# Key and value projections of a fused attention layer: one PSUM accumulation per output, or eight rounds summed in SBUF

## The diff under test

- The contraction of c_kv, k_s, v_s and k_pe is cut into eight rounds of two tiles. A round is eight jobs (four of k_s and v_s, one of k_pe, three of c_kv); each sums its two tiles in one of three pairs of PSUM banks, and VectorE adds the pair to sums in SBUF (`k_raw`, `v_f`, `kpe_acc`, `ckv`), which in round 0 it sets with the bias. A job stands at about two for three units of the stream (`job_step`), from the 47th on one for three units.
- Shift, scale and gate chunks have 256 columns. A round of the stream is 4 units of shift, one of k_s and v_s, one of c_kv, 4 of scale; seven of the eight gate chunks stand among the `mg` chunks. The stream has 302 units.
- The weights of k_pe leave the stream and lie whole in SBUF. Split weights have four slots, high parts of the tokens three rounds of slots (`HS`), low parts overwrite x.
- x is one tensor, loaded first; its squares are summed over tiles on TensorE with the matrix of ones (32 matmuls for 2), ahead of the stream. VectorE multiplies by rstd before the modulation is known (`xn`), ScalarE applies shift and scale (`h`), VectorE takes the low part; GpSimd keeps only its part of the weights' split.
- 16 small constant loads become 7; two biases are held at a time.
- The attention's stages stand from the last job's step `_e` on, in another spacing.

```diff
+MC = 256
...
+ROUNDS = KT // 2
 STREAM = []
-for _n in range(4):
-    if _n > 1:
-        STREAM += [("ckv", 0, 2 * _n - 3)]
-    STREAM += [("shift", _n, a) for a in range(8)]
-    if _n:
-        STREAM += [("ckv", 0, 2 * _n - 2)]
-    STREAM += [("scale", _n, a) for a in range(8)]
-for _n in range(3):
-    STREAM += [("ckv", 0, 5 + _n)] + [("gate", _n, a) for a in range(8) if _n < 2]
-STREAM += [("cq", 0, a) for a in range(2)] + [("kpe", 0, 0)] + [("cq", 0, a) for a in range(2, 8)]
-for _n in range(8):
-    STREAM += [("ks", 0, _n) if _n < 4 else ("vs", 0, _n - 4)]
-    STREAM += [(("gb", "ga")[_n // 4], _n // 2 % 2, 4 * (_n % 2) + a) for a in range(4)]
-    if 4 <= _n < 7:
-        STREAM += [("uq", _n - 4, a) for a in range(2)]
-for _kind, _chunks, _units in (("qs", range(2), 8), ("mg", range(8), 8), ("wb", range(4), 4), ("wa", range(4), 4),
-                               ("wo", range(4), 8)):
-    for c in _chunks:
-        STREAM += [(_kind, c, a) for a in range(_units)]
-        if _kind == "mg" and c in (3, 6):
-            STREAM += [("gate", 2 + (c > 3), a) for a in range(8)]
+for _m in range(ROUNDS):
+    STREAM += run_of("shift", _m, 4) + [("ksv", 0, _m), ("ckv", 0, _m)] + run_of("scale", _m, 4)
+STREAM += run_of("gate", 0, 4) + run_of("cq", 0, 8) + run_of("gb", 0, 8) + run_of("gb", 1, 8) + run_of("qs", 0, 8) + run_of("qs", 1, 8)
+STREAM += run_of("ga", 0, 8) + run_of("uq", 0, 2) + run_of("ga", 1, 4) + run_of("uq", 1, 2) + run_of("ga", 1, 8, 4) + run_of("uq", 2, 2)
+for _c in range(8):
+    STREAM += run_of("mg", _c, 8) + run_of("gate", _c, 4 * (_c > 0))
+for _kind, _n in (("wb", 4), ("wa", 4), ("wo", 8)):
+    for _c in range(4):
+        STREAM += run_of(_kind, _c, _n)
 U_END = len(STREAM)
+assert U_END % 2 == 0
...
+JOBS = 8
+KPE_JOB, CKV_JOB = 4, 5
+N_JOBS = ROUNDS * JOBS
+JOB0 = 11
+def job_step(j):
+    lead = min(j, 46)
+    return JOB0 + lead + lead // 2 + 3 * (j - lead)
...
+plan(1, "rstd")
+for _k in range(6):
+    plan(1, "xn", _k)
...
+for _m in range(ROUNDS):
+    for _k in (2 * _m, 2 * _m + 1):
+        _s = last_unit("scale", _m) + (_m > 0) + (_m > 2)
+        plan(_s, "h", _k)
+        plan(_s, "h_lo", _k, dve=_m > 0)
+        if _k + 6 < KT:
+            plan(_s + 2, "xn", _k + 6)
+    for _kind, _free in (("ksv", KPE_JOB - 1), ("ckv", JOBS - 1)):
+        _u = AT[_kind, 0, _m]
+        plan(_u + 1 if _m < 2 else max(_u - 2, job_step(JOBS * (_m - 2) + _free) + 2), "split", _u)
+plan(6, "kpe_w")
+plan(14, "consts")
+for _j in range(N_JOBS):
+    plan(job_step(_j), "job", _j, dve=1)
+_e = job_step(N_JOBS - 1)
+for _t in range(KB_MLA):
+    plan(_e, "ckv_out", _t, act=2)
+plan(_e + 1, "ks_rope", 0, dve=1)
+plan(_e + 2, "ks_rope", 1, dve=1)
+plan(_e + 2, "kpe_half")
...
+S0_AT = _e + 13
...
-            def ckv_piece(i):
...
+            def job(j):
+                m, i, b = j // JOBS, j % JOBS, job_banks(j)
+                if j >= 3:
+                    pe.wait_ge(kv_out, j - 2)
+                else:
+                    pe.wait_ge(x_root, 2)
                 if i == 0:
...
+                    wait_split(pe, AT["ksv", 0, m])
+                elif i == KPE_JOB:
+                    pe.wait_ge(kpe_w_ready, 1)
+                elif i == CKV_JOB:
+                    wait_split(pe, AT["ckv", 0, m])
+                wk = split_of(AT["ksv" if i < KPE_JOB else "ckv", 0, m])
+                for kk in range(2):
+                    if i == 0:
+                        pe.wait_ge(h_lo, 2 * m + kk + 1)
+                    h = (hi[:, m % HS, kk, :], lo[:, 2 * m + kk, :])
+                    if i < KPE_JOB:
+                        col = kk * N + i * P
+                        for half in range(2):
+                            rows = slice(WIN0 + half * HALF, WIN0 + half * HALF + HALF)
+                            for n, (x_part, w_part) in enumerate(PASS):
+                                ins_ = mm(ps[:, b + half, 0:HALF], wk[:, w_part, col:col + P], h[x_part][:, rows],
+                                          start=kk == 0 and n == 0, stop=kk == 1 and n == 2)
+                    elif i == KPE_JOB:
+                        both = kpe_w[:, 2 * m + kk, :, :].rearrange("p l n -> p (l n)")
+                        for n in range(2):
+                            for half, rows in enumerate((slice(0, N), slice(N, TOK))):
+                                ins_ = mm(two_banks(b)[:, rows], both, h[n][:, rows], start=kk == 0 and n == 0, stop=kk == 1 and n == 1)
+                    else:
+                        for t in range(2):
+                            rows = slice((2 * (i - CKV_JOB) + t) * P, (2 * (i - CKV_JOB) + t) * P + P)
+                            for n, (x_part, w_part) in enumerate(PASS):
+                                ins_ = mm(ps[:, b + t, :], h[x_part][:, rows], wk[:, w_part, kk * N:kk * N + N],
+                                          start=kk == 0 and n == 0, stop=kk == 1 and n == 2)
+                ins_.then_inc(kv_full, 1)
...
+            pe.wait_ge(const_made, 1)
+            for k in range(KT):
+                pe.wait_ge(squared, k + 1)
+                mm(ps[:, 0, :], ones[:, :], sq[:, k % 2, 0:N], start=k == 0, stop=k == KT - 1)
+                mm(ps[:, 1, 0:CTX], ones[:, :], sq[:, k % 2, N:TOK], start=k == 0, stop=k == KT - 1).then_inc(sq_summed, 1)
...
+                    elif stage == "xn":
+                        dve.wait_ge(x_rstd, 3)
+                        tt(x[:, i, :], x[:, i, :], rstd[:, :], ALU.mult).then_inc(x_normed, 1)
...
+                    elif stage == "job":
+                        dst, src = job_out(i)
+                        dve.wait_ge(kv_full, i + 1)
+                        if i >= JOBS:
+                            dve.wait_ge(kv_out, i - JOBS + 1)
+                            tt(dst, src, dst, ALU.add).then_inc(kv_out, 1)
+                        elif i >= CKV_JOB:
+                            dve.wait_ge(const_in, 5 * 16)
+                            tt(dst, src, kv_bias.unsqueeze(1).broadcast_to([P, 2, RANK]), ALU.add).then_inc(kv_out, 1)
+                        else:
+                            dve.wait_ge(small_in, 16)
+                            col = (i + 1) % 5
+                            ts(dst, src, bias_F[:, col:col + 1], None, ALU.add).then_inc(kv_out, 1)
...
+                        m = i // 2
+                        act.wait_ge(x_normed, i + 1)
+                        act.wait_ge(scale_ready, m + 1)
+                        if m >= HS:
+                            act.wait_ge(kv_full, JOBS * (m - HS + 1))
+                        for cols, v in ((slice(0, SEQ), 0), (slice(SEQ, TOK), 1)):
+                            n = edge(act.activation(x[:, i, cols], x[:, i, cols], ACT.Identity, bias=shift[:, i, v:v + 1], scale=scale1[:, i, v:v + 1]))
+                        act.wait_ge(scalar_step, n)
+                        act.copy(own[:, i, :], x[:, i, OWN0:OWN0 + OWN])
+                        act.copy(hi[:, m % HS, i % 2, :], x[:, i, :]).then_inc(h_hi, 1)
```

More of the change, by code:

```diff
@@ L43 @@
 WIN = OWN + 2 * WINDOW
-REST = P
-MAIN = TOK - REST
-CTX0 = SEQ - REST
+WIN0 = SEQ - WIN
+OWN0 = WIN0 + WINDOW
 KEYS = WIN + CTX
+HALF = KEYS // 2
 N = 512
+MC = 256
 UNIT = 1024
@@ L53, with run_of @@
 KB_SWA = 5
+def run_of(kind, c, n, first=0):
+    return [(kind, c, a) for a in range(first, n)]
+ROUNDS = KT // 2
 STREAM = []
-for _n in range(4):
-    if _n > 1:
-        STREAM += [("ckv", 0, 2 * _n - 3)]
-    STREAM += [("shift", _n, a) for a in range(8)]
-    if _n:
-        STREAM += [("ckv", 0, 2 * _n - 2)]
-    STREAM += [("scale", _n, a) for a in range(8)]
-for _n in range(3):
-    STREAM += [("ckv", 0, 5 + _n)] + [("gate", _n, a) for a in range(8) if _n < 2]
-STREAM += [("cq", 0, a) for a in range(2)] + [("kpe", 0, 0)] + [("cq", 0, a) for a in range(2, 8)]
-for _n in range(8):
-    STREAM += [("ks", 0, _n) if _n < 4 else ("vs", 0, _n - 4)]
-    STREAM += [(("gb", "ga")[_n // 4], _n // 2 % 2, 4 * (_n % 2) + a) for a in range(4)]
-    if 4 <= _n < 7:
-        STREAM += [("uq", _n - 4, a) for a in range(2)]
-for _kind, _chunks, _units in (("qs", range(2), 8), ("mg", range(8), 8), ("wb", range(4), 4), ("wa", range(4), 4),
-                               ("wo", range(4), 8)):
-    for c in _chunks:
-        STREAM += [(_kind, c, a) for a in range(_units)]
-        if _kind == "mg" and c in (3, 6):
-            STREAM += [("gate", 2 + (c > 3), a) for a in range(8)]
+for _m in range(ROUNDS):
[7 more added lines that the diff above has]
+        STREAM += run_of(_kind, _c, _n)
 U_END = len(STREAM)
+assert U_END % 2 == 0
 AT = {x: u for u, x in enumerate(STREAM)}
-PIECED = 6
-PIECES = 6
-KV_KINDS = ("ckv", "kpe", "ks", "vs")
+KV_KINDS = ("ksv", "ckv")
+MOD_KINDS = ("shift", "scale", "gate")
 def is_kv(u):
     return STREAM[u][0] in KV_KINDS
-def is_pieced(u):
-    return STREAM[u][0] == "ckv" and STREAM[u][2] < PIECED
 KV_NO = [sum(is_kv(v) for v in range(u)) for u in range(U_END)]
-W_NO = [sum(is_kv(v) and not is_pieced(v) for v in range(u)) for u in range(U_END)]
```

(221 more changed lines are left out.)

472 lines of the change are left out of this document (125 added, 347 removed).

## What the kernel has to compute

```python
def _rmsnorm(x, g):
    return x * lax.rsqrt(jnp.mean(x * x, axis=-1, keepdims=True) + EPS) * g

def reference(...):                    # x 512x2048, ctx 256x2048, float32
    shift, scale, gate = split(silu(c) @ w_ada + b_ada, 3)          # w_ada 2048x6144
    shift_c, scale_c, gate_c = split(silu(c_ctx) @ w_ada + b_ada, 3)
    h   = _rmsnorm(x, norm_g) * (1 + scale) + shift
    h_c = _rmsnorm(ctx, norm_g) * (1 + scale_c) + shift_c
    # one projection, w_in 2048x8768, split into c_q, c_kv (512 each), k_pe (64), gate_a (1024),
    # q_s (1024), k_s, v_s (256 each), gate_b (1024), mg_a, mg_b (2048 each)
    lat, cx = _branch_inputs(h, ...), _branch_inputs(h_c, ...)
    a_heads = _mla_latent(...)         # 8 heads, keys and values from rmsnorm(c_kv) @ w_ukv and k_pe: 512 + 256 keys
    b_heads = _swa_latent(...)         # 16 heads, |i-j| <= 128 on k_s, v_s, all context keys and a sink
    y_a = (a_heads * silu(gate_a)) @ w_branch_a
    y_b = (b_heads * silu(gate_b)) @ w_branch_b
    out = (sigmoid(mg_a) * y_a + sigmoid(mg_b) * y_b) @ w_out
    return _rmsnorm(x + gate * out, final_g)
```

## The kernel as it stood

| | |
|---|---|
| time, median of two runs | 604.07 us (602.89 and 605.24) |
| the profiled execution: its own time, and the span of its slowest core | 607.04 us, 605.5 us |
| spans and mean granted TensorE clock of the 8 cores | 595.8 to 605.5 us, 0.952 to 0.966 |
| busy, slowest core: PE, PEld, DVE, ACT, POOL | 490.8, 267.0, 249.9, 123.4, 71.9 us |
| moved by DMA | 174.99 MB, mean 289 GB/s |
| chain that ended last | PE 59%, DMA 17%, DVE 7%, SP's queue 6%, issue 4% |

### One profiled run, no edit

The page is one execution under the profiler, slowest core; times in us unless marked ns, Lnnn a source line. Parts: engine busy times, 40 slices in busy tenths (PEclk is TensorE's granted clock), DMA queues, the critical chain, the costliest instruction groups (busy, mean ns, idle before and its releaser), DMA issues.

```text
span 605.5 us, 7959 instructions; the slowest of 8 cores (595.8 to 605.5 us)
## 1 busy us (share of the span) xinstructions
PE 490.8 (81%) x2608; PEld 267.0 (44%) x2608; DVE 249.9 (41%) x412; ACT 123.4 (20%) x240; POOL 71.9 (12%) x69
## 2 busy tenths in 40 slices
PE   1122758898889999999997899989999999987671
PEld 0001124455455677675674364435555455422120
DVE  1342443342535332433343647766335315453213
ACT  0332221121313211312112223422214010000001
POOL 0000143352536211211110000000000000000000
PEclk9999859989899979999999999979999999989987
DMA  7999987869677973676799999999877999999991
GB/s 204 283 320 322 340 300 262 302 212 339 222 270 273 300 261 140 226 279 226 264 332 312 352 314 318 337 347 324 290 275 275 333 340 353 312 333 328 352 348 37
DMA packets 27302, 174.99 MB, mean 289 GB/s; under 512 B 4224, under 2 KB 4608, under 8 KB 7040
## 3 DMA queue, kind: packets, MB, share of 16 engines
q1 hardware_dynamic: 25616, 167.28, 80.3%
q10 hardware_dynamic: 1648, 7.21, 4.2%
HBM read 173.95 MB, written 0.52 MB: 288 GB/s over the span
## 4 chain that ended last, share of the span: by engine, by line
PE 59%; DMA 17%; DVE 7%; SPq 6%; issue 4%; ACT 3%; POOL 2%; DVEq 0%; ACTq 0%; POOLq 0%
PE ps L552 17%; DMA raw<-in_stream 16%; PE ps L575 12%; PE ps L600 5%; PE ps L536 4%; PE ps L601 4%; SPq L491 4%; PE ps L653 3%; PE ps L664 3%; PE ps L588 2%; POOL w_ckv L506 2%; PE ps L713 1%; PE ps L802 1%; DMA bias_bc<-in_bias_bc 1%; SPq L477 1%
## 5 line engine op out<-in xcount | busy, mean ns | idle before, releaser
L552 PE MATMUL ps<-raw,own 128*64 128x512 f32 x480 | 119.1, 623 | 0.0
L536 PE MATMUL ps<-raw,small 128*2 128x512 f32 x384 | 58.4, 698 | 53.1 <-DMA raw<-in_stream 53.1
L552 PEld LDWEIGHTS ps<-raw,own 128*64 128x64 f32 x480 | 30.6, 140 | 50.6 <-issue 48.3
L552 PE MATMUL ps<-raw,m_F 128*64 128x512 f32 x128 | 32.7, 631 | 14.6 <-DMA raw<-in_stream 14.6
L536 PEld LDWEIGHTS ps<-raw,small 128*2 128x2 f32 x384 | 6.1, 82 | 81.3 <-issue 81.1
L575 PE MATMUL ps<-w_ckv,main_hi 128*128 128x512 f32 x120 | 41.2, 426 | 0.0
L600 PE MATMUL ps<-main_hi,w 128*128 128x320 f32 x128 | 37.7, 317 | 0.0
L601 PE MATMUL ps<-main_hi,w 128*128 128x256 f32 x128 | 35.0, 281 | 0.0
L506 POOL TENSOR_TENSOR w<-raw,w 128x448 fp32r<-128x448 f32 x11 | 19.2, 1743 | 102.7 <-ACT w L837 102.7
L575 PEld LDWEIGHTS ps<-w_ckv,main_hi 128*128 128x128 f32 x120 | 22.7, 200 | 15.1 <-issue 10.8
L1031 DVE TENSOR_TENSOR w<-raw,w 128x576 fp32r<-128x576 f32 x11 | 8.3, 756 | 44.8 <-ACT w L837 44.8
(11 more groups left out here) (242 smaller groups left out, 821.0 us busy)
## 6 DMA issues: line engine op xcount, KB each, us to landing
raw<-in_stream SPq DMA_DIRECT2D x151, 1024.0 KB, 9.6
x_main<-in_x_main SPq DMA_DIRECT2D x4, 1280.0 KB, 14.6
w_uk<-in_w_uk ACTq DMA_DIRECT2D x1, 2048.0 KB, 11.2
w_uv<-in_w_uv ACTq DMA_DIRECT2D x1, 2048.0 KB, 13.3
bias_bc<-in_bias_bc ACTq DMA_DIRECT2D x15, 128.0 KB, 7.6
x_rest<-in_x_rest SPq DMA_DIRECT2D x4, 256.0 KB, 20.1
x_own<-in_x_own ACTq DMA_DIRECT2D x1, 512.0 KB, 11.5
fin_g<-in_final_g ACTq DMA_DIRECT2D x1, 512.0 KB, 15.2
```

The source lines that it names most:

```text
L536: ins_ = mm(ps[row:row + 2, bank, :], silu_c[:, k, :], raw[:, (u - 1 + k % 4 // 2) % RAWS, k % 2 * N:k % 2 * N + N], start=k < 4, stop=k > ...
L552: ins_ = mm(ps[row:row + OWN, bank, :], tokens[:, k, :], raw[:, u % RAWS, k % 2 * N:k % 2 * N + N], start=k < 2, stop=k >= 2 * UNITS_OF[ki ...
```

## On the chip

Change in run time: +3.9%.

The changed kernel takes 629.1 us where the kernel before takes 605.4 us on the same chip: ratio 1.039, 95% interval 1.037 to 1.041. It is slower, by about 24 us; 592 us was forecast, in a range of 566 to 618.

What follows compares the result with a forecast made beforehand. TensorE was taken to bound the middle and the weight stream both ends: 496 us to the attention's end (445 busy, 13, 18 and 20 of waits), then 81 us of loading and a 15 us tail gave 592 us, range 566 to 618.

Steps and rivals of the forecast that it cites:

- TensorE's path to the point behind the attention: Start to the attention's end: 445 us busy, 13 until x, 18 for the chain, 20 of other waits, 496 us.
- the products of keys and values would begin early: Start of the kernel: the first key and value job begins near 63 us, where the first product started at 84 us.
- the ones matmuls cost 28 us: Ahead of the stream: sixteen pairs of ones matmuls for one take 28 us of TensorE, most in formerly idle time.
- 64 additions on VectorE would hide: In the key and value rounds: VectorE's 64 further additions, under three PSUM slots, were expected to hide.
- 20 us of other waits: Up to the attention's end: TensorE idles 20 us beyond the waits for x and the chain.
- the 445 us of busy time: TensorE's work up to the attention's end: 436 - 14 - 3 - 2 + 28 = 445 us.
- the 31 forecast: Idle TensorE before the first job: 13 us until x is there and 18 us for the chain.
- 12 units of lead: Weight stream: 12 units taken as buffered ahead of TensorE, leaving 53 of 65 to load after the attention.
- The second term: After the attention: 53 units not yet buffered, 81 us, and the 15 us tail.
- The strongest way to the other side: Eight rounds: front-loaded jobs starve the DMA, loss not made up, cold ones matmuls add: 625 us; chance of slower 0.21.

## Looking back

### Why the prediction was wrong

The change made the kernel slower, 629.1 us for 605.4, mainly because the ring of the weight stream was held by key and value units that had landed but couldn't be split yet. With the last three c_kv units put 4 to 8 places later in the stream, and nothing else changed, the kernel took 613.9 us: 15 of the 24 us. In the changed kernel loads had waited 53.5 us for splits between 150 and 245 us, with the three units later 28.6 us. Spreading the last attention stages over 14 more units gave 7 us by itself, and with both, and the sum of squares on VectorE, the kernel took 608.9 us.

The prediction took the time as TensorE's path to the point behind the attention from which loading sets the time, 496 us (522 in the kernel before), plus loading of what is then left, 96 us: 592.

- That the products of keys and values would begin early, near 63 us for 84: right, 58.8 us. That the ones matmuls cost 28 us and mostly fill idle time: right, they cost 28.2 us, and without them the time stayed at 629.3 us. That 64 additions on VectorE would hide: right as far as the trace tells; the additions show up in TensorE's waits with 4 us.
- The term that failed is "20 us of other waits", for which no row was named, and with it the 445 us of busy time. That point came at 516.9 us, 3 us behind the attention's last product. TensorE was busy 455 us up to there and idle 62. Of these, 25 us lie ahead of 60 us, for the 31 forecast (waits for x and the chain to the first job). The other 37 us, for 20, and the 10 us more of busy time came mostly from two places. The first is the held ring: from 180 to 240 us TensorE was busy 48 us at a clock of 0.83 and idle 11.6 us, 8.0 of them until a load landed and 3.2 until VectorE, with a split ahead in its queue, had added up a job; with the c_kv units later it was busy 59 us at 1.00. It was there to be read ahead of the run, from the steps at which `plan` sets the splits against the places of their units; the prediction counted 12 units of lead as always there.
- The second place is 320 to 400 us, at the head of the attention: busy 64.8 us at a clock of 0.86, for 70.6 us at 1.00 before, and the DMA busy 71% for 98%. The waits there are short and many, 15 us in all, nearly all of them for VectorE, the longest 5.1 us for the second part of the window keys. All variants have this hollow (67% to 74% DMA). What opens it was not tried; that the stages stand closer behind each other and behind the last jobs is only argued.
- The second term, 96 us for what is left, was 109 us. It assumed a full ring at that point, so 53 units to load. At 516.9 us some 143 MB of 175.0 had moved, which leaves 61 units, and 61 times 1.52 us (0.52 MB at 345 GB/s) and the tail of 15 us give 108 us. The same sum for the kernel before gives with a full ring 39 units and 74 us, where its trace has 83 us from 522.4 us to the end: a check on the kernel at hand would have shown that it is 9 us short.
- The strongest way to the other side was named with 625 us: a DMA that starves in the eight rounds and cannot catch up. The time is right to 4 us, and so is the kind of loss. The reason was half right. From 60 to 150 us the load queue waited 55 us for units that TensorE was still to use and 29 us for splits, which is the load that was named; from 150 to 180 us it waited 1.5 and 15 us. What could be undone for 15 us was the hold of the ring by late splits, and the ones matmuls had no part in it. Its weight, 0.21 for slower, was too low.

Where the earlier start went: with the ring free, the kernel was 7.5 MB, 22 us of loading, ahead of the kernel before at 320 us (94.2 for 86.7 MB). From 320 to 520 us it moved 54.3 MB for 64.2. Part of that is the plan itself: the attention ends 14 units, 7.3 MB, earlier in the stream. With the attention's stages spread over these 14 units as well, and the sum of squares on VectorE, it moved 57.0 MB. The rest goes with the waits and the lower clock at the head of the attention; no run takes these away, so their share is not shown.

### What to carry to other kernels

In a ring that is loaded in order, the lead isn't the number of slots but that number less the longest time, in steps, that an entry stays after its turn (here 12 less 10): compare, entry by entry, the step at which it is freed with its place. Where the end of a kernel is bound by loading, keep account of the bytes moved by a given time; once both have nothing but loading left, the difference in bytes is the difference of the spans (7.1 MB at 520 us, 20.5 us, for 20.8 us here; 2.4 MB, 7 us, for 6.6 us with the c_kv units later). Taken before the attention has ended it is less exact: with the attention spread, where it ended at 524.5 us, the bytes at 520 us give 11 us for 14.3. And try a sum of terms on the kernel at hand first, since it is known there what it must give.

### What the runs showed of the hardware

Pauses cost TensorE more than their length. From 38 to 60 us, in which it was busy 10.1 of 22 us, the granted clock was 0.58, so most of the stretch ran at the lower level of 1.2 GHz. It was 0.58 as well from 190 to 200 us, behind the wait of 3.2 us for VectorE, though TensorE was busy 9.0 of these 10 us:

```profile
190.00:200.00 10.00, 8.99 (x48) 5.82 (x47) 2.95 (x5) 1.05 (x1) 1.71 (x1) 0.58 0.98 295
200.00:210.00 10.00, 9.71 (x73) 6.20 (x72) 4.41 (x6) 5.14 (x10) 0.00 (x0) 1.00 0.56 211
```

In the held stretch from 180 to 240 us the loss by the clock is, by an estimate from its row, 48.4 us times 0.17, about 8 us, near the 10.8 us that TensorE was busy less than in the kernel with the three units later. The Trainium skill says in "TensorE: Matmul & The Clock Gate", Part 1, that "the default state is throttled, and activity releases the throttle"; the two rows agree, as the clock came back to 1.00 with TensorE at work. The row of the granted clock doesn't show all of it: it has 1.00 from the start, yet the first 512-wide pair of ones records, at 13.5 us, took 2.04 us, and those from 19.6 us on 0.86 to 0.89 us, with TensorE busy without a gap between.

Float32 matmuls on two stationary columns cost by the columns moved: 384 records of 512 took 58.4 us of TensorE's busy time before, 768 of 256 took 57.8 us after. Halving the chunks for twice the number was free there; the weight loads beside them, which overlap, rose from 6.1 to 13.9 us.
